# Expert weights as three contiguous blocks per expert, and an overflow load as three indirect transfers

**Profiler page.** The page is one execution under the profiler, slowest core; times in us unless marked ns, Lnnn a source line. Parts: engine busy times, 40 slices in busy tenths (PEclk is TensorE's granted clock), DMA queues, the critical chain, the costliest instruction groups (busy, mean ns, idle before and its releaser), DMA issues.

```text
span 1371.7 us, 25970 instructions; the slowest of 8 cores (1346.8 to 1371.7 us)
## 1 busy us (share of the span) xinstructions
PE 1061.7 (77%) x7882; PEld 699.4 (51%) x7882; DVE 690.9 (50%) x1228; ACT 675.8 (49%) x1105; POOL 590.6 (43%) x730
## 2 busy tenths in 40 slices
PE   2545557788888875833999999999997999484883
PEld 1222224444555553522777777777775777262431
DVE  2787678889989875562122222222221222025784
ACT  3776678888778772200433433333332333123773
POOL 6666674545452222114344445444443444111552
PEclk9866689999999987855899999999999999797997
DMA  8998899999988999299699999999999799947996
GB/s 180 196 134 142 140 145 138 142 142 148 142 179 121 139 140 191 107 148 188 153 236 235 235 225 235 227 234 230 218 202 240 189 237 213 227 140 280 289 285 179
DMA packets 75542, 259.67 MB, mean 189 GB/s; under 512 B 24070, under 2 KB 30982, under 8 KB 56080
## 3 DMA queue, kind: packets, MB, share of 16 engines
q0 software_dynamic: 48592, 144.04, 65.6%
q1 hardware_dynamic: 26816, 113.96, 25.5%
HBM read 432.78 MB, written 111.15 MB: 397 GB/s over the span
## 4 chain that ended last, share of the span: by engine, by line
PE 48%; DVE 16%; DMA 12%; issue 11%; ACT 7%; POOL 3%; DVEq 1%; another core or an unknown queue 1%; ACTq 0%; POOLq 0%; SPq 0%
PE ps L774 22%; PE ps L791 11%; DMA yscr<-sb_R 4%; PE ps L492 3%; DVE sb_R L1181 3%; PE ps L752 3%; DMA sb_R<-sb_R 2%; DMA sb_R<-wall,sb_R 2%; DVE sb_R L1277 2%; DMA sb_R<-h2scr,sb_R 1%; PE ps L656 1%; PE ps L837 1%; POOL sb_R L1715 1%; DMA sb_R<-ident 1%; DVE sb_R L1177 1%
## 5 line engine op out<-in xcount | busy, mean ns | idle before, releaser
L774 PE MATMUL ps<-sb_R 128*128 128x256 bf16 x3008 | 349.3, 274 | 12.8 <-DMA sb_R<-wall,sb_R 11.1
L774 PEld LDWEIGHTS ps<-sb_R 128*128 128x128 bf16 x3008 | 294.7, 98 | 66.6 <-issue 14.1
L1875 POOL DMA_INDIRECT yscr<-sb_R x94 | 94.8, 1009 | 295.7 <-DVE sb_R L1640 288.4
L1632 DVE TENSOR_TENSOR sb_R<-sb_R,ps 128x512 bf16<-128x512 f32 x94 | 64.6, 688 | 294.0 <-PE ps L774 292.1
L791 PE MATMUL ps<-sb_R 128*128 128x512 bf16 x752 | 179.8, 381 | 20.4 <-DVE sb_R L1632 20.4
L1640 DVE COPY sb_R<-ps 128x512 f32<-128x512 f32 x94 | 65.0, 692 | 179.9 <-PE ps L791 122.4
L1074 ACT ACTIVATE sb_R<-ps 128x512 f32<-128x512 f32 x94 | 56.2, 599 | 180.9 <-PE ps L774 180.1
L1068 ACT COPY sb_R<-ps 128x1024 bf16<-128x1024 bf16 x94 | 90.6, 1015 | 92.1 <-PE ps L752 92.1
L1860 POOL DMA_INDIRECT sb_R<-h2scr,sb_R x94 | 97.4, 1036 | 76.0 <-DVE sb_R L1609 39.9
L1081 ACT COPY sb_R<-ps 128x512 f32<-128x512 f32 x94 | 55.8, 593 | 140.6 <-PE ps L791 100.2
L791 PEld LDWEIGHTS ps<-sb_R 128*128 128x128 bf16 x752 | 71.0, 97 | 91.8 <-issue 24.8
(11 more groups left out here) (250 smaller groups left out, 2020.7 us busy)
## 6 DMA issues: line engine op xcount, KB each, us to landing
sb_R<-wall POOLq DMA_DIRECT2D x57, 1024.0 KB, 19.7
wbf<-wall POOLq DMA_DIRECT2D x39, 1024.0 KB, 29.1
sb_R<-wbf SPq DMA_DIRECT2D x39, 1024.0 KB, 15.8
sb_R<-xin SPq DMA_DIRECT2D x48, 512.0 KB, 18.4
sb_R<-yscr SPq DMA_DIRECT2D x16, 1024.0 KB, 8.1
xscr<-sb_R SPq DMA_DIRECT2D x16, 512.0 KB, 17.6
sb_R<-xscr SPq DMA_DIRECT2D x16, 512.0 KB, 9.0
sb_R<-sb_R POOLq DMA_DIRECT2D x16, 512.0 KB, 8.6
```

The costliest lines, as they stand in the source:

```text
L774: ins = pe.matmul(bank(b)[:, q * 256:(q + 1) * 256], lhsT=w_[:, c, f * P:(f + 1) * P], rhs=hTs[s % 2][:, c, :], start=(c == 0), stop=(c == 7))
L1632: dve.tensor_tensor(hid[s % 2][:, fp * 2:fp * 2 + 2, :], sgs[fp].rearrange("p (q t) -> p q t", q=2), bank(3 + 2 * fp).rearrange("p (q t) - ...
L1875: pool.indirect_dma_start(y_d, bass.IndirectOffsetOnAxis(ap=didx[:, blk:blk + 1], axis=0), Yb[k % NY], None, bounds_check=breg(2 * T_OWN - ...
```

**Starting point.**

| What | us |
|---|---|
| median of 3 runs | 1375.13 (1374.83 to 1381.11) |
| the profiled execution's own time | 1373.3 |
| span of its slowest core (core 1) | 1371.7 |
| spans of the 8 cores | 1346.8 to 1371.7 |
| TensorE busy on core 1 | 1061.7 |
| DMA moved on core 1 | 259.67 MB, 144.04 MB of it by GpSimd's software queue |

**Task.**

```python
def hierarchical_moe(h, ...):            # top-1 group of 4, then top-2 of its 8 experts
    ...
    for g in range(N_GROUPS):
        a = jnp.einsum('td,edf->tef', t, w_gate[g])     # D = 1024, F = 512
        u = jnp.einsum('td,edf->tef', t, w_up[g])
        hid = jax.nn.silu(a) * u * combine[:, g, :, None].astype(t.dtype)
        out = out + jnp.einsum('tef,efd->td', hid, w_down[g])
```

**Change tried.** The tensor of all expert weights, and its bfloat16 scratch, are laid out as expert, block (gate, up, down), partition, element, where before the three blocks stood side by side in each partition's row. Each direct transfer moves the same bytes as before. The indirect overflow load, which fetched one row of 12288 elements for each partition, becomes three of 4096 elements, each with a column of row indices of its own; TensorE waits for the third. VectorE makes three columns of indices for each overflow step, where it made one.

```diff
--- before.py
+++ after.py
@@ -32,7 +32,7 @@
 LATE = []
 NWG, NWD, NY = 4, 3, 5
 NS = NE + NOVF
-RW = 51840
+RW = 51888
 
 STEPS = []
 for _E in range(NE):
@@ -116,9 +116,9 @@
     wout_d = dt("w_out", [D, D], F32, kind="ExternalInput").ap()
     wrt_d = dt("w_rt", [D, 36], F32, kind="ExternalInput").ap()
     brt_d = dt("b_rt", [1, 36], F32, kind="ExternalInput").ap()
-    wall_d = dt("wall", [NE, P, 12288], F32, kind="ExternalInput").ap()
+    wall_d = dt("wall", [NE, 3, P, 4096], F32, kind="ExternalInput").ap()
     cst_d = dt("cst", [P, 2 * P + 41], F32, kind="ExternalInput").ap()
-    wbf_d = dt("wbf", [NE, P, 12288], BF16, kind="Internal").ap()
+    wbf_d = dt("wbf", [NE, 3, P, 4096], BF16, kind="Internal").ap()
     h2_d = dt("h2scr", [T_OWN, D], BF16, kind="Internal").ap()
     xs_d = dt("xscr", [T_OWN, D], F32, kind="Internal").ap()
     y_d = dt("yscr", [2 * T_OWN, D], F32, kind="Internal").ap()
@@ -135,7 +135,7 @@
     ident_d = dt("ident", [P, P], F32, kind="ExternalInput").ap()
     invf_d = dt("invf", [P, 32], F32, kind="ExternalInput").ap()
     out_d = dt("out", [T_OWN, D], F32, kind="ExternalOutput").ap()
-    wallr = wall_d.rearrange("e p n -> (e p) n")
+    wallr = wall_d.rearrange("e k p n -> (e k p) n")
 
     with ExitStack() as st:
         sb = lambda name, shape, dtp=F32: st.enter_context(nc.sbuf_tensor("sb_" + name, shape, dtp))
@@ -148,7 +148,7 @@
 
 
         Z = Zone(Rt, 0, RW)
-        gidx = Z(NB, I32); didx = Z(NB, I32); oidx = Z(NOVF + 1, I32)
+        gidx = Z(NB, I32); didx = Z(NB, I32); oidx = Z(3 * NOVF, I32)
         w1 = Z(NT); w2 = Z(NT)
         cst = Z(2 * P + 41)
         iota = cst[:, 0:P]; utri32 = cst[:, P:2 * P]; pc1 = cst[:, 2 * P:2 * P + 1]
@@ -416,7 +416,7 @@
                     sp.wait_ge(*pcL[PC.index(E) // 5].at(3 * min(5, len(PC) - PC.index(E) // 5 * 5) - 1))
                     for k, ring in enumerate((wgs, wus)):
                         ld, n = gu_land(E)
-                        sp.dma_start(out=ring[E % NWG], in_=wbf_d[E, :, k * 4096:(k + 1) * 4096].rearrange("p (c f) -> p c f", c=8)
+                        sp.dma_start(out=ring[E % NWG], in_=wbf_d[E, k, :, :].rearrange("p (c f) -> p c f", c=8)
                                      ).then_inc(*ld.do(n + k))
 
                 def load_d(E):
@@ -424,7 +424,7 @@
                         sp.wait_ge(*e_d.at(4 * STEP_OF["b", E - NWD] + 3))
                     sp.wait_ge(*pcL[PC.index(E) // 5].at(3 * min(5, len(PC) - PC.index(E) // 5 * 5) - 1))
                     ld, n = d_land(E)
-                    sp.dma_start(out=wds[E % NWD], in_=wbf_d[E, :, 8192:12288].rearrange("p (c d) -> p c d", c=4)).then_inc(*ld.do(n))
+                    sp.dma_start(out=wds[E % NWD], in_=wbf_d[E, 2, :, :].rearrange("p (c d) -> p c d", c=4)).then_inc(*ld.do(n))
 
                 for s in range(NS):
                     if s > 0:
@@ -764,7 +764,7 @@
                             ld, n = gu_land(j)
                             pe.wait_ge(*ld.at(n + 1))
                         else:
-                            pe.wait_ge(*wovL.at(j))
+                            pe.wait_ge(*wovL.at(3 * j + 2))
                     for w_, b, e_ in ((wg_, 2 + 2 * fp, e_g), (wu_, 3 + 2 * fp, e_u)):
                         if s > 0:
                             pe.wait_ge(*(e_si if e_ is e_g else e_hd).at(2 * (s - 1) + fp))
@@ -1612,7 +1612,7 @@
                 dve.wait_ge(*after())
                 dve.tensor_reduce(ebf, cmp2, AX.X, ALU.add).then_inc(*nxt())
                 dve.wait_ge(*after())
-                dve.tensor_scalar(ebf, ebf, float(P), pc1, ALU.mult, ALU.add).then_inc(*nxt())
+                dve.tensor_scalar(ebf, ebf, 3.0 * P, pc1, ALU.mult, ALU.add).then_inc(*nxt())
                 dve.wait_ge(*after())
                 dve.tensor_scalar(ebf, ebf, -1.0, None, ALU.add).then_inc(*nxt())
                 dve.wait_ge(*after())
@@ -1621,7 +1621,8 @@
                     dve.wait_ge(*xsS[k].at(1))
                 for k in range(4):
                     dve.wait_ge(*h2S[k].at(3))
-                dve.tensor_copy(oidx[:, 0:NOVF], ebf).then_inc(*d_ov.do(0))
+                for k in range(3):
+                    dve.tensor_scalar(oidx.rearrange("p (j k) -> p j k", k=3)[:, :, k], ebf, float(k * P), None, ALU.add).then_inc(*d_ov.do(k))
 
 
                 def emul(s, fp):
@@ -1779,8 +1780,7 @@
                 def cast_expert(E):
                     g, m = PC.index(E) // 5, PC.index(E) % 5
                     for k in range(3):
-                        sl = slice(k * 4096, (k + 1) * 4096)
-                        pool.dma_start(out=wbf_d[E, :, sl], in_=wall_d[E, :, sl]).then_inc(*pcL[g].do(3 * m + k))
+                        pool.dma_start(out=wbf_d[E, k, :, :], in_=wall_d[E, k, :, :]).then_inc(*pcL[g].do(3 * m + k))
 
                 def casts(s):
                     for E in cast_slot.get(s, []):
@@ -1802,14 +1802,14 @@
                         pool.wait_ge(*e_u.at(2 * STEP_OF["b", E - NWG] + 1))
                     for k, ring in enumerate((wgs, wus)):
                         ld, n = gu_land(E)
-                        pool.dma_start(out=ring[E % NWG], in_=wall_d[E, :, k * 4096:(k + 1) * 4096].rearrange("p (c f) -> p c f", c=8)
+                        pool.dma_start(out=ring[E % NWG], in_=wall_d[E, k, :, :].rearrange("p (c f) -> p c f", c=8)
                                        ).then_inc(*ld.do(n + k))
 
                 def load_d(E):
                     if E >= NWD:
                         pool.wait_ge(*e_d.at(4 * STEP_OF["b", E - NWD] + 3))
                     ld, n = d_land(E)
-                    pool.dma_start(out=wds[E % NWD], in_=wall_d[E, :, 8192:12288].rearrange("p (c d) -> p c d", c=4)).then_inc(*ld.do(n))
+                    pool.dma_start(out=wds[E % NWD], in_=wall_d[E, 2, :, :].rearrange("p (c d) -> p c d", c=4)).then_inc(*ld.do(n))
 
                 def clear_gathers():
 
@@ -1864,8 +1864,11 @@
                 def load_ov(j):
                     if j >= 1:
                         pool.wait_ge(*e_d.at(4 * STEP_OF["o", j - 1] + 3))
-                    pool.indirect_dma_start(wov, None, wallr, bass.IndirectOffsetOnAxis(ap=oidx[:, j:j + 1], axis=0),
-                                            bounds_check=breg(NE * P - 1), oob_is_err=False).then_inc(*wovL.do(j))
+                    for k in range(3):
+                        c = 3 * j + k
+                        pool.indirect_dma_start(wov[:, k * 4096:(k + 1) * 4096], None, wallr,
+                                                bass.IndirectOffsetOnAxis(ap=oidx[:, c:c + 1], axis=0),
+                                                bounds_check=breg(NE * 3 * P - 1), oob_is_err=False).then_inc(*wovL.do(c))
 
                 def scatter(s):
                     for h, blk in enumerate(step_blocks(s)):
@@ -1894,7 +1897,7 @@
                     pool.wait_ge(*xsS[k].at(1))
                 pool.memset(wov.bitcast(F32), 0.0).then_inc(*e_zero.do(4))
                 pool.wait_ge(*e_zero.at(4))
-                pool.wait_ge(*d_ov.at(0))
+                pool.wait_ge(*d_ov.at(2))
                 load_ov(0)
                 for s in range(NS):
                     if s + 4 < NS:
@@ -1959,7 +1962,8 @@
     b_rt = np.ascontiguousarray(np.concatenate([f(inp["b_router_group"])[0], f(inp["b_router_expert"])[0]], axis=0)[None, :])
     rows = lambda a, nc_, n: f(a)[0].reshape(NE, nc_, P, n).transpose(0, 2, 1, 3).reshape(NE, P, nc_ * n)
     wall = np.ascontiguousarray(np.concatenate([rows(inp["w_expert_gate"], 8, 512), rows(inp["w_expert_up"], 8, 512),
-                                                rows(inp["w_expert_down"], 4, D)], axis=2))
+                                                rows(inp["w_expert_down"], 4, D)], axis=2)
+                                .reshape(NE, P, 3, 4096).transpose(0, 2, 1, 3))
     ar = np.arange(P, dtype=np.float32)
     cst = np.ascontiguousarray(np.concatenate([np.broadcast_to(ar[None, :], (P, P)),
                                                (ar[:, None] < ar[None, :]).astype(np.float32), ar[:, None] + 1.0,
```

**Effect.** The kernel now needs 1.2% more time.

The changed kernel takes 1395.52 us (median) beside 1376.38 us for the kernel before in the same comparison: a ratio of 1.0120 (95% interval 1.0094 to 1.0146), slower by 1.2%, some 16.5 us. 1.0120 times the 1375.13 us of the table is 1391.6 us. The medians count all seven executions of each kernel, while the ratio leaves out three slow ones (two of after, in which the cores of one die had a granted clock of 0.84 to 0.86 in place of 0.88 to 0.90, and one of before), so the medians differ by more than the ratio says.

The account below looks back on a forecast made before the run. The prediction took TensorE to set the expert stage's end, with DMA transfers close behind. Allowing 2 us for hidden loads and 3 for stalling ones, less some layout relief, gave about +3 us: 1378 us, range 1356 to 1394.

Parts of the forecast that it names:

- No bytes and no matmul are removed: Whole kernel: the change takes away no bytes moved and no matmul.
- Little is to be expected from the layout: Expert weights: 16 KB rows 48 KB apart become adjacent; each was already contiguous, so little gain was expected.
- 2.6 us of later landing: Expert steps: the third indirect transfer of a set goes out 2.6 us after the first, landing about 10.3 us after it.
- 9.2 us of slack: Expert steps: at least 9.2 us before TensorE needs the overflow load, from 20.3 - 11.1.
- the loads that were hidden: Expert steps: 13 overflow loads causing no stall before; at most about 1.1 us lost each, 2 us allowed together.
- the two that stall: Expert steps: two overflow loads TensorE already waited for; up to 2.6 us more lost each, 3 us allowed together.
- some relief from the layout: Backlogged part of the expert stage: adjacent blocks give back some time, bringing the sum to about +3 us.
- The strongest way to the other side: Expert stage, 1000 to 1200 us: two thirds of TensorE's 27.9 us loss return, about 1357 us; faster had chance 0.27.
- the backlog: Software DMA queue late in the expert stage: overflow load of 20.29 us and scatter of 48.00 us in the chain.
- The sum: Expert stage: 2 us for hidden loads plus 3 for stalling ones, less some layout relief, about +3 us.
- blocks that are read slower: Expert stage with TensorE and DMA both at their limit: slower reads would lengthen it, the upper end, 1394 us; slower had 0.30.
- No change within half a per cent: Whole kernel: the time stays within half a per cent of before, chance 0.43.

**Why the prediction was right in its range and wrong in its reasons.**

The main cause: splitting the overflow load in three makes it 45 transfers in place of 15; no expert overflowed, so they carry no data, but each sends 144 small packets, and TensorE and ScalarE stall in the expert steps in which they are issued. The three transfers, with the longer index tile that they need, alone made the kernel before slower by 0.88% (interval 0.40 to 1.35%), out of 1.20% for the whole change; six transfers made it slower by 5.2%. The second cause is the copies of expert weights into the bfloat16 scratch, which now write contiguous blocks: done that way alone, they cost 0.56% (0.26 to 0.87%). With the copies put back into 8 KB packets, the changed kernel is at 1.0075 of the time before. The two parts alone sum to 1.44%, which agrees with 1.20% within their intervals.

That both causes act is shown; that the transfers are the larger one is the order of the estimates, and their intervals overlap. In the profiled execution of the change the three parts are nearly equal as means of the cores: the expert steps begin 4.3 us later (the copies), the steps that issue a load lose 3.6 us, and moved addresses make all steps together some 4 us longer. Between the slowest core before and the slowest after, the later beginning is 14.1 of 17.9 us.

- *No bytes and no matmul are removed.* Right: 259.67 MB before, 259.68 MB after, 7882 matmuls in both.
- *Little is to be expected from the layout, since each row was contiguous before.* This step failed, on one of the two things that the layout does. Blocks that are read side by side neither gained nor cost anything that was resolved: with three transfers the kernel is at 1.0075 with contiguous blocks and at 1.0088 without. But contiguous rows of a DRAM-to-DRAM copy were merged, and each of the 39 copies went out in 32 packets of 32 KB in place of 128 of 8 KB. Beside them the loads of x, the layer's input, waited: in one stretch of 10 us both queues passed 48 packets, the copies' took 87.2% of the engines' time and those of x 7.8%; in the same stretch before, x's queue moved 0.43 MB in place of 0.15. The worst landing of x rose from 51.7 to 70.1 us between the slowest cores, and ScalarE waited 20 to 32 us for x on four of eight cores, 5 to 6 us before. The last core began the expert steps at 664.6 us, not 651.5. The Trainium skill, page "DMA: Bandwidth & Descriptors", section "Queues, rings and completion order", says that a DMA engine goes round its queues and drains a whole packet of one before it turns to the next, where a packet is typically 9 to 17 descriptors. The profile's packets don't show where such a group ends; that the two queues passed 48 and 48 of them here agrees with turns that don't go by bytes, and shows no more. The prediction looked for the change only in the expert steps and never at the copies' packets.
- *Thirty more transfers cost 2.6 us of later landing against 9.2 us of slack: 2 us for the loads that were hidden, 3 for the two that stall, less some relief from the layout, so about 3 us.* The sign was right and the price was taken from the wrong thing; no run shows the relief. Issue times were as read (1.01 us each), and what TensorE waits for the overflow load rose only from 11.4 to 14.0 us (means of the cores). The cost that was missed is the disturbance of everything else: in the profiled execution a step that issues three transfers lasted up to 16.04 us, from its first gate matmul to the next step's, where 11.47 was usual before, with transposes stopping inside a run without a wait, and ScalarE taking up operands 4 us after they were done. Over the kernel this was 3.6 us as the mean of the cores and 13.0 on the worst, and in other kernels with three transfers 2.7 to 10.4 us as a mean and up to 39 on one core. The trace of before gave no hint of this price: there the steps that issue the single transfer lost 0.1 us.
- *Not in the prediction at all: the addresses.* The index tile grew from 16 to 45 words, so every tile behind it moved by 116 bytes, and the 64 gate and up matmuls of a step took 7.37 us in place of 7.28. The growth alone gave expert steps of 11.56 us where they were 11.47; a tile of 48 words, a move by 128 bytes, gave 11.47 again. That is 4 us of 45 steps; in the time alone it wasn't resolved (1.0012, interval 0.9991 to 1.0034).
- *The strongest way to the other side, adjacent blocks that are read faster and shrink the backlog.* Nothing of it was seen.
- *The sum and the likeliest case.* +3 us was forecast and 16.5 measured. The range's end, 1394 us, lies above the 1391.6 us that the ratio gives from the time before (the median of all executions of the change, 1395.52, is just beyond it). That the range held is luck: its upper end was set for blocks that are read slower, of which nothing was seen. No change within half a per cent was called likeliest, and it was not the outcome.

Left open: by which way the small packets stop TensorE and ScalarE. Instructions and signals between engines are late alike, inside runs without waits, and that doesn't tell which comes first. Nor is it known why the stalls keep to one die: in all five kernels with three or six transfers the four cores of one die lose time and those of the other at most 3 us, cores 4 to 7 in three of them and 0 to 3 in two, so the small packets of a core don't suffice to stall it. How the causes add up on the slowest core changes from run to run, since another core is the slowest.

**What to carry to other kernels.**

Count packets, not bytes: an indirect transfer whose indices are all out of range still sent 144 small packets for its 128 rows here, and splitting it multiplies that price (1.0088 with three, 1.0519 with six); keep it whole, or try to skip it (not tried here). Before making a DRAM copy contiguous, ask what shares the DMA engines with it, since larger packets make the copy's landing shorter (median 29.1 to 19.7 us here, and 24.2 with the large copies alone) and another queue's worst landing longer. When a small tile at the front of SBUF grows, pad it so that the tiles behind it keep their alignment (moves by 128 and by 384 bytes cost nothing here), and check that a step without the change takes the same time as before.

**What was not expected of the hardware.**

- A matmul's time depends on where its operands lie: 64 matmuls with 256 columns took 7.28 us, and 7.37 us with all tiles moved by 116 bytes; moves by 128 and by 384 bytes cost nothing (undisturbed steps 11.47 and 11.48 us). Which operand causes it wasn't tried.
- Empty indirect transfers stall engines that don't use them: with six of them issued in 8 us, 1267 small packets passed in 10 us, the data rate fell to 68 GB/s, and TensorE stopped between transposes for up to 1.20 us at a time. Nearly all of the stalls are on the cores of one die, though all eight cores issue as many transfers (in the change, the stops of TensorE come to 0.9 to 7.4 us on cores 4 to 7 and to nothing on cores 0 to 3).
- Copies of the same 1 MB in 32 packets in place of 128 took 19.7 us in place of 29.1 (median to landing), while the longest landing of another queue's loads on the slowest core grew from 51.7 to 70.1 us.
